# A feed-forward stage whose second summed weight unit gets a tile of its own, with three ring tiles taken in turn

**Trace summary.** One profiled execution on the slowest core, in us unless ns is written; L12 is line 12 of the kernel. 1 busy time (PEld: TensorE's weight loads), 2 busy tenths in 40 slices (PEclk: granted clock), 3 DMA queues, 4 the chain that ended last, 5 costly groups with the idle time before them and its releaser, 6 DMA issues.

```text
span 3268.4 us, 39620 instructions
## 1 busy us (share of the span) xinstructions
PE 3212.7 (98%) x16757; PEld 2741.0 (84%) x16757; DVE 2173.1 (66%) x1778; ACT 1384.7 (42%) x938; POOL 26.0 (1%) x24
## 2 busy tenths in 40 slices
PE   9999999999999999999999999999999999999998
PEld 8888888888888888888888888888888877777886
DVE  7566566667686666665465777764556888888456
ACT  4333555433344444443333443343333555555332
POOL 0000000000000000000000000000000000000000
PEclk9999999999999999999999999999999999999999
DMA  8645456677545555555645445654454777777663
GB/s 312 218 155 181 173 210 215 215 267 281 207 179 206 189 182 194 178 199 193 219 164 196 173 170 195 218 214 167 162 186 168 233 217 215 233 217 257 245 219 118
DMA packets 293467, 665.08 MB, mean 203 GB/s; under 512 B 11560, under 2 KB 17492, under 8 KB 282324
## 3 DMA queue, kind: packets, MB, share of 16 engines
q1 hardware_dynamic: 264720, 577.02, 50.5%
q10 hardware_dynamic: 18052, 65.13, 5.4%
q0 software_dynamic: 10560, 20.97, 3.6%
HBM read 638.43 MB, written 24.64 MB: 203 GB/s over the span
## 4 chain that ended last, share of the span: by engine, by line
PE 83%; DVE 7%; DMA 5%; issue 3%; ACT 2%; ACTq 0%; POOL 0%; DVEq 0%; POOLq 0%
PE ps L1226 42%; PE ps L1347 36%; PE ps L1221 4%; DMA wraw<-in_w 3%; DMA part_a<-in_w 2%; DVE wlo L2856 1%; PE ps L1351 1%; DVE wlo L1942 1%; ACT whi L1114 1%; DVE part_a L2006 1%; DVE tile_t L2006 0%; DMA wraw<-in_xattn_v 0%; DVE tok L2178 0%; DVE tok L2183 0%; ACT h_block L1124 0%
## 5 line engine op out<-in xcount | busy, mean ns | idle before, releaser
L1942 DVE TENSOR_TENSOR wlo<-wraw,whi 128x2048 fp32r<-128x2048 f32 x469 | 1062.3, 2277 | 542.5 <-ACT whi L717 535.2
L717 ACT ACTIVATE whi<-wraw 128x2048 fp32r<-128x2048 f32 x469 | 888.9, 1904 | 1133.3 <-PE ps L1226 612.7
L1226 PE MATMUL ps<-whi,act_hl 128*128 128x512 f32 x2128 | 661.8, 392 | 1.8 <-DVE wlo L1942 1.5
L1347 PE MATMUL ps<-act_hl,whi 128*128 128x512 f32 (+1 forms) x2656 | 612.4, 375 | 0.6 <-DVE m_k L2053 0.6
L1347 PEld LDWEIGHTS ps<-act_hl,whi 128*128 128x128 f32 x2656 | 475.3, 189 | 81.6 <-DVE m_k L2053 0.7
L1226 PEld LDWEIGHTS ps<-whi,act_hl 128*128 128x128 f32 x2128 | 396.1, 188 | 84.7 <-issue 1.9
L1226 PE MATMUL ps<-wlo,act_hl 128*128 128x512 f32 x1064 | 414.4, 389 | 0.0
L1347 PE MATMUL ps<-act_hl,wlo 128*128 128x256 f32 (+1 forms) x2416 | 337.6, 283 | 0.0
L1347 PEld LDWEIGHTS ps<-act_hl,wlo 128*128 128x128 f32 (+1 forms) x2416 | 321.3, 191 | 11.1
L1347 PE MATMUL ps<-whi,act_hl 128*128 128x512 f32 x928 | 287.0, 391 | 2.8 <-DVE h_block L2006 2.8
L1226 PE MATMUL ps<-whi,f_h 128*128 128x512 f32 x672 | 262.3, 390 | 1.8 <-DVE gate_t L2006 1.8
(11 more groups left out here) (360 smaller groups left out, 3256.3 us busy)
## 6 DMA issues: line engine op xcount, KB each, us to landing
wraw<-in_w_in SPq DMA_DIRECT2D x118, 1024.0 KB, 5.2
wraw<-in_w SPq DMA_DIRECT2D x112, 1024.0 KB, 5.7
wraw<-in_ffn_in SPq DMA_DIRECT2D x88, 1024.0 KB, 4.9
wraw<-laid_narrow_units SPq DMA_DIRECT2D x68, 1024.0 KB, 4.8
wraw<-in_ffn_out SPq DMA_DIRECT2D x44, 1024.0 KB, 5.1
wraw<-in_w_branch SPq DMA_DIRECT2D x16, 1024.0 KB, 5.1
wraw<-in_w_mix_out SPq DMA_DIRECT2D x16, 1024.0 KB, 7.3
wraw<-in_w_out SPq DMA_DIRECT2D x16, 1024.0 KB, 5.3
```

Source lines behind the costliest of these rows:

```text
L717: act.activation(whi[:, slot, k, c], wraw[:, slot, k, c], ACT.Copy).then_inc(hi_done, 1)
L1226: ins = pe.matmul(o, x, wk, start=first and n == 0, stop=stop and n == 2, skip_group_check=True)
L1347: return pe.matmul(o, left, right, start=start, stop=stop, skip_group_check=True)
L1942: dve.tensor_tensor(wlo[:, slot, k, c], wraw[:, slot, k, c], whi[:, slot, k, c].bitcast(F32), ALU.subtract).then_inc(lo_done, 1)
```

**Starting point.**

- time, three runs: 3262.05 us median (3260.14 to 3263.53)
- the profiled execution: 3270.19 us, its span 3268.4 us
- TensorE busy over the span: 3212.7 us (98%), granted clock 0.994
- blocks 1 to 10 of the changed stage: about 2571 to 3013 us, some 44.2 us each
- eleven stretches of 43 or 44 us from 2558 to 3040: five at granted clock 0.96, six at 1.00
- DMA engines' busy share in blocks 2 to 9: 0.75 to 0.76, 225 to 227 GB/s
- accumulating DMA of unit 5 (`part_a`), issue to landing: 10.6 to 11.9 us in the chain
- accumulating DMA of unit 8 (`wraw`), issue to landing: 9.2 to 9.9 us in the chain
- one matmul of 512 columns, start to start: 0.227 us (22 in 5 us)

**Task.**

```python
def swiglu_ffn(x, w1, w3, w2):
    return (jax.nn.silu(x @ w1) * (x @ w3)) @ w2
```

**Patch.** Unit 8's sum gets a tile `part_c`; its first term is loaded by SyncE once unit 8 of the block before is split, and GpSimd adds the second term as soon as that has landed, instead of waiting for the third sum. It loads 8 plain units per block where there were 7. Units 2, 3, 6, 9 and 11 take three ring tiles in turn. ScalarE copies the turned block before it rounds unit 8, not after. `h_block` moves, and the second layer's low parts `f_l2` move. At the start of the stage, the copy of the second half of block 0's up product moves ahead of unit 4's rounding, and unit 2 of block 1 waits for the read of those PSUM banks (`block0_read`) and not for the product that follows. At the end, the split of the second hidden block moves behind the loop.

```diff
--- before.py
+++ after.py
@@ -56,7 +56,8 @@
 UNITS = _n
 
 
-PARTS = ["a", "k0", "d", "b", "a", "k1", "a", "d", "k0", "a", "k1"]
+PARTS = ["a", "r", "r", "b", "a", "r", "a", "c", "r", "a", "r"]
+TURNS = (2, 3, 6, 9, 11)
 
 
 def part(i, j):
@@ -317,11 +318,13 @@
         f_g = place("f_g", Y1 + 24 * KB, [P, CB, T])
 
         part_a = [place(f"part_a{n}", X0 + 8 * n * KB, [P, CB, UNIT]) for n in range(2)]
-        part_in_ring = {"b": 3, "k1": 0, "k0": 1, "d": 2}
+        part_c = place("part_c", X0 + 24 * KB, [P, CB, UNIT])
+        part_in_ring = {"b": 3, "r0": 1, "r1": 2, "r2": 0}
         tile_t = [place(f"tile_t{n}", X0 + (16 + 2 * n) * KB, [P, UNIT]) for n in range(4)]
         first_t, v_t, w_t, fifth_t = tile_t
         mix_x = place("mix_x", X0 + 24 * KB, [P, 4, CB, P])
-        h_block = place("h_block", X0 + 24 * KB, [P, CB, T])
+        h_block = place("h_block", Y1 + 24 * KB, [P, CB, T])
+        f_l2 = [place(f"f_l2{n}", at, [P, CB, T], F32R) for n, at in ((0, Y1 + 8 * KB), (1, A0 + 4 * KB))]
         mix_h = place("mix_h", Y1, [P, 4, CB, P], F32R)
         mix_l = place("mix_l", Y1 + 8 * KB, [P, 4, CB, P], F32R)
         gate_t = place("gate_t", Y1 + 16 * KB, [P, NT, UNIT])
@@ -413,7 +416,7 @@
         silu_used = sem("silu_used")
         gate_used = sem("gate_used")
         hidden_ready = sem("hidden_ready")
-        part_in = {name: sem(f"part_in_{name}") for name in ("a0", "a1", "d", "b", "k0", "k1")}
+        part_in = {name: sem(f"part_in_{name}") for name in ("a0", "a1", "b", "c", "r0", "r1", "r2")}
         first_sum_in = sem("first_sum_in")
         second_sum_in = sem("second_sum_in")
         third_sum_made = sem("third_sum_made")
@@ -430,6 +433,7 @@
         hidden_turned = sem("hidden_turned")
         turned_copied = sem("turned_copied")
         block0_hidden = sem("block0_hidden")
+        block0_read = sem("block0_read")
         hidden_out = sem("hidden_out")
         stage_in = [sem(f"stage_in{n}") for n in range(2)]
         bias_made = sem("bias_made")
@@ -462,13 +466,16 @@
             t, r = ROW_AT[name]
             return pcol[:, t, r + c:r + c + n]
 
+        def turn_of(i, j):
+            return 5 * (i - 1) + TURNS.index(j)
+
         def part_name(i, j):
             name = PARTS[j - 1]
-            return f"a{i % 2}" if name == "a" else name
+            return f"a{i % 2}" if name == "a" else f"r{turn_of(i, j) % 3}" if name == "r" else name
 
         def part_raw(i, j):
-            name = PARTS[j - 1]
-            return part_a[i % 2][:, :, :] if name == "a" else wraw[:, part_in_ring[name]]
+            name = part_name(i, j)
+            return part_a[i % 2][:, :, :] if name[0] == "a" else part_c[:, :, :] if name == "c" else wraw[:, part_in_ring[name]]
 
         def flat(x):
             return x.rearrange("p (k t) -> p k t", k=CB)
@@ -663,31 +670,42 @@
             def load_part(i, j, mat, u):
                 sp.dma_start(part_raw(i, j), rows(mat, u * UNIT, i * UNIT)).then_inc(part_in[part_name(i, j)], 16)
 
+            ring = BASE["ffn2_in"]
+
+            def turn_free(i, j):
+
+                n = turn_of(i, j) - 3
+                if n < 0:
+                    sp.wait_ge(lo_done, ring + (5, 6, 8)[n + 3])
+                elif TURNS[n % 5] == 3:
+                    sp.wait_ge(third_sum_made, n // 5 + 1)
+                else:
+                    sp.wait_ge(lo_done, part(n // 5 + 1, TURNS[n % 5]))
+
             for i in range(1, FB):
-                ring = BASE["ffn2_in"]
                 sp.wait_ge(lo_done, part(i - 2, 10) if i > 2 else ring)
                 load_part(i, 1, gate, 0)
-                sp.wait_ge(lo_done, part(i - 1, 9) if i > 1 else ring + 5)
+                turn_free(i, 2)
                 load_part(i, 2, gate, 2)
-                sp.wait_ge(lo_done, part(i - 1, 8) if i > 1 else ring + 6)
-                load_part(i, 3, up, 1)
                 if i > 1:
                     sp.wait_ge(fourth_sum_made, i - 1)
                 else:
                     sp.wait_ge(lo_done, ring + 7)
                 load_part(i, 4, gate, 1)
-                sp.wait_ge(lo_done, part(i - 1, 11) if i > 1 else ring + 8)
-                load_part(i, 6, up, 2)
-                sp.wait_ge(lo_done, part(i, 2))
-                load_part(i, 9, gate, 3)
-                sp.wait_ge(lo_done, part(i, 6))
-                load_part(i, 11, up, 3)
+                if i > 1:
+                    sp.wait_ge(lo_done, part(i - 1, 8))
+                else:
+                    sp.wait_ge(mixes_ready, 1)
+                load_part(i, 8, up, 0)
+                for j, mat, u in ((3, up, 1), (6, up, 2), (9, gate, 3), (11, up, 3)):
+                    turn_free(i, j)
+                    load_part(i, j, mat, u)
             w.at("unit", 11 * (FB - 1))
             for cb in range(NB):
                 if cb == 0:
                     sp.wait_ge(fourth_sum_made, FB - 1)
                 else:
-                    sp.wait_ge(lo_done, part(FB - 1, (0, 11, 9, 8)[cb]))
+                    sp.wait_ge(lo_done, part(FB - 1, (0, 6, 9, 11)[cb]))
                 load(rows(down, 0, cb * UNIT))
             with sp.Fori(1, FB) as i, w.loop(i, 1, FB - 1, {"unit": 4}):
                 for cb in range(NB):
@@ -1148,8 +1166,8 @@
             act.wait_ge(conv_done, n + 1)
             act.activation(f_a[:, :, :], f_a[:, :, :], ACT.Silu).then_inc(silu_done, 1)
             hi_part(1, 3)
+            save_half(f_b, 2048, ring + 8)
             hi_part(1, 4)
-            save_half(f_b, 2048, ring + 8)
             for i in range(1, FB):
                 hi_part(i, 5)
                 if i == 1:
@@ -1162,9 +1180,9 @@
                 act.activation(first_t[:, :], ps[:, 0:UNIT], ACT.Copy).then_inc(first_copied, 1)
                 hi_part(i, 6)
                 hi_part(i, 7)
-                hi_part(i, 8)
                 if i > 1:
                     copy_turned(i - 1, (2, 4))
+                hi_part(i, 8)
                 hi_part(i, 9)
                 act.activation(fifth_t[:, :], ps[:, 5 * UNIT:6 * UNIT], ACT.Copy).then_inc(fifth_copied, 1)
                 hi_part(i, 10)
@@ -1626,7 +1644,7 @@
                 if i > 1:
                     pe.wait_ge(gates_read, 2 * (i - 1))
                 else:
-                    pe.wait_ge(silu_used, w.at("used"))
+                    pe.wait_ge(block0_read, 1)
                 part_products(both(2 * CB), (1, 6), (1, 6), ())
                 if i > 1:
                     pe.wait_ge(ups_read, 2 * (i - 1))
@@ -1648,6 +1666,8 @@
                 part_products(both(3 * CB), (3, 7), (), (3, 7))
 
             def ffn(first_of, by_tiles=False):
+                lows = f_l2 if by_tiles else f_l
+
                 def gate_up(first=False):
                     pe.wait_ge(conv_done, w.now("conv") + 1)
                     w.at("conv")
@@ -1685,7 +1705,7 @@
                             pe.wait_ge(conv_done, w.now("conv") + 1)
                         elif fresh and cb == 2:
                             pe.wait_ge(silu_used, w.at("used"))
-                        products(T_BLOCK, 1, f_h[parity], f_l[parity], cb * 1024, fresh=fresh, last=last)
+                        products(T_BLOCK, 1, f_h[parity], lows[parity], cb * 1024, fresh=fresh, last=last)
 
                 piece(True, False, 0)
                 with pe.Fori(0, FB // 2 - 1) as i, w.loop(i, 0, FB // 2 - 1, {"unit": 8, "hidden": 2}):
@@ -1702,7 +1722,7 @@
                         pe.wait_ge(lo_done, unit)
                         slot = (unit - 1) % SLOTS
                         for k in range(CB):
-                            for n, (wt, op) in enumerate(((whi, f_h[0]), (whi, f_l[0]), (wlo, f_h[0]))):
+                            for n, (wt, op) in enumerate(((whi, f_h[0]), (whi, lows[0]), (wlo, f_h[0]))):
                                 x = mm(ps[:, cb * 1024 + h * UNIT:cb * 1024 + h * UNIT + UNIT], op[:, k, h * P:h * P + P],
                                        wt[:, slot, k, :], False, k == CB - 1 and n == 2)
                         x.then_inc(unit_done if h else tile_done, 1)
@@ -1920,11 +1940,11 @@
         def _(pool):
 
             for i in range(1, FB):
-                second = rows(a["w3_2"][0], 0, i * UNIT)
+                up = a["w3_2"][0]
                 pool.wait_ge(lo_done, part(i, 1))
-                pool.dma_start(part_a[i % 2][:, :, :], second, accum_op=ALU.add).then_inc(first_sum_in, 16)
-                pool.wait_ge(third_sum_made, i)
-                pool.dma_start(part_raw(i, 8), second, accum_op=ALU.add).then_inc(second_sum_in, 16)
+                pool.dma_start(part_a[i % 2][:, :, :], rows(up, 0, i * UNIT), accum_op=ALU.add).then_inc(first_sum_in, 16)
+                pool.wait_ge(part_in["c"], 16 * i)
+                pool.dma_start(part_c[:, :, :], rows(up, UNIT, i * UNIT), accum_op=ALU.add).then_inc(second_sum_in, 16)
 
 
         @block.vector
@@ -2884,7 +2904,7 @@
                 p = n % 2
                 dve.wait_ge(stage_in[p], 16 * (n // 2 + 1))
```

(7 more changed lines are left out.)

**Forecast.** TensorE was taken to bound the changed stage, apart from its waits. Removing 17.5 us of waits and 8.6 us of lowered clock, 26.1 us, leaves 3236 us; 2 us for new waits gives 3238 us, 8 in 10 between 3231 and 3250.

**After the run.** New time over old: 0.9921, so faster.

The changed kernel takes 3238.70 us (median of four runs, 3237.80 to 3239.79); the kernel before took 3262.79 us beside it (3260.14 to 3263.95). The ratio is 0.9921, interval 0.9909 to 0.9934: 24.1 us faster.

What follows compares the result with a forecast made beforehand.

Steps and rivals of the forecast that it cites:

- 17.5 us of TensorE's waits: Changed stage: 12.9 us for ScalarE's copy in six inner blocks, 2.8 us at the start, 1.8 us at the end, all removed.
- 8.6 us of lowered clock: Changed stage: five of eleven stretches show clock 0.96 instead of 1.00, about 1.7 us lost in each, to be regained.
- 2 us for new waits: Allowance for small new waits, added to 3236 us to give 3238 us.
- The clock term: TensorE's longer waits also lower its clock: 4% of a 43 or 44 us stretch, about 1.7 us, 8.6 us in all.
- the start: Start of the stage: TensorE waits 2.8 us for block 0's product; after the change it needs only the PSUM read.
- the sum's early start: Inner blocks: unit 8's sum begun a block earlier, helping remove 12.9 us of waits for ScalarE's copy.
- the copy's earlier place: Inner blocks: ScalarE's copy of the turned block goes ahead of unit 8's sum, helping remove 12.9 us of waits.
- the end: End of the stage: TensorE waits 1.8 us for gate sums behind two splits; the change leaves one split less.
- The feared side: Accumulating DMAs share engines, unit 5's sum lands 9.5 us later, costing 49 us: 3285 us; chance of any slower result 0.04.
- The time that unit 5's low part has to spare: Next candidate to delay TensorE: unit 5's low part ended 5.8 us before TensorE began unit 5; expected to hold.

**Why the prediction was right.**

The main cause of the 24.1 us: before the change the two accumulating DMAs of a block, which add up its weight units 5 and 8, stood in series in a loop from one block to the next, 43.9 us a round (mean of nine) where TensorE needs 41.7 us a block. The second had to wait until VectorE had read unit 8's ring tile for another sum, the third. The sum's own tile, with its first term loaded early, lets the second transfer start 0.75 us behind the first, and TensorE sets the pace again: from the third round on a round takes 41.7 us. With the tile, both stage ends and the copy at its old place the kernel took 3237.5 us beside 3269.7 us before; with the copy's move as the only change 3265.2 us; with the whole change but unit 8's accumulating DMA held back until the third sum 3309.6 us beside 3267.8 us before, 49.3 us a round.

**The sum.** The forecast took 17.5 us of TensorE's waits and 8.6 us of lowered clock (five stretches at 1.7 us) off the time before, left 2 us for new waits and came to 3238 us; 3238.7 us was measured. The two profiled executions, set side by side (before's took 3270.2 us, more than its timed runs), show where it went. The marks are the end of block 0's last products (when it releases ScalarE), the first and the last turning (TensorE's transposes) of a hidden block, and the end of the span:

| | before | after | less | forecast by its terms |
|---|---|---|---|---|
| block 0's end to first turning | 2571.3 to 2630.3, 59.0 us | 2568.0 to 2622.2, 54.2 us | 4.8 us | 2.8 + 1.7 = 4.5 us |
| first turning to last | 2630.3 to 3027.0, 396.7 us | 2622.2 to 2995.6, 373.4 us | 23.3 us | 12.9 + 1.8 + 4 x 1.7 = 21.5 us |
| last turning to end of span | 241.4 us | 241.5 us | none | none |

No new wait came, so the 2 us left for them were not needed. The profiled pair moved 4.8 + 23.3 = 28.1 us in this stage, 2.0 us more than the 26.1 us of the sum; the medians moved 24.1 us, 2.0 us less. That 3238 us came within 1 us is therefore partly luck: the terms were read from an execution of 3270.2 us and taken off a median of 3262.1 us, and the 2 us for waits that never came filled the gap. The kernel before took 3262.8, 3269.7 and 3267.8 us in its three groups of runs, so the same change reads as 24 or as 32 us; what moves the kernel before was not tested.

**The clock term.** That a wait of 2.8 us costs 1.7 us more in lowered clock was read from stretches at 0.96. With the start alone put back the kernel had one such wait, its first stretch stood at 0.96 again, and it took 3242.4 us, 4.6 to 4.9 us above its neighbours: 2.8 + 1.7 = 4.5 us.

**Which part earns it.** The forecast took the sum's early start, the copy's earlier place, the start and the end as joint causes, and here it was too generous. The sum's tile alone, with the loads and ring turns that belong to it, carries the middle; the start is worth about 4.7 us; moving ScalarE's copy of the turned block ahead of unit 8's rounding adds nothing to the tile (3237.5 us without it); the split moved at the end adds nothing either (3237.8 us with it put back), since the 1.8 us wait there was VectorE running late from the same loop. The waits view named the copy, but the copy was only the last link: with it moved alone, TensorE waited 11.7 us for unit 8's low part where it had waited 12.9 us for the copy. The forecast had unit 8's sum begun a block earlier; that holds for the load of its first term only. The accumulating DMA starts 21.3 us ahead of unit 5's first product (2685.13 and 2706.44 us) where it started 3.2 us ahead (2715.56 and 2718.76 us), some 18 us earlier.

**The feared side.** The strongest way to a slower kernel was that two accumulating DMAs issued together delay unit 5's sum by 9.5 us and bring 3285 us. Unit 5's transfer got shorter instead, 8.6 us where it was 10.9 (medians), though the DMA share rose from 0.76 to 0.89. Unit 8's transfer did get long, 16.1 us where it was 9.4, but it has 23.1 us. The time that unit 5's low part has to spare, forecast to hold at 5.8 us, is 7.1 us.

**What I had wrong on the way.** Before the run with the copy's move alone I expected the 1.4 us that it takes out of the loop to shorten each block, 3251 us. The loop stayed at 43.9 us in the mean, and the kernel took 3265.2 us, since the store of the copied block now fell into the second transfer and made it 10.6 us (9.4 before). With the store sent later the transfer was 9.6 us, the loop 43.3 us and the kernel 3260.0 us beside 3267.8 us before, still short of the 3254 to 3259 us that I then expected.

**Open.** Why the held-back sum took 15.8 us and not 10.6, and why unit 5's transfer got shorter, was not tested apart. The tile, the early load of its first term and the three ring tiles taken in turn were together in every run; that they gain nothing without the early second transfer is shown, but not what each is worth.

**What to carry to other kernels.**

When a repeating stage is slower than its busiest engine, look in the chain of waits for two appearances of the same instruction one round apart and add up what lies between: if that loop is longer than the engine's own work, shorten or cut the loop, and expect the last wait named in it to move elsewhere when only that link is moved. Here the accumulating transfer needed a buffer that is free early more than it needed to be fast: 16.1 us with 23.1 us to land in is worth more than 9.4 us with TensorE's next block waiting behind it. The Trainium skill, "DMA: Bandwidth & Descriptors", rules for kernel authors, says that an accumulating DMA reads its destination and writes it later, so an access to the same bytes must be ordered by a semaphore. The changed kernel does so, awaiting the tile's first term before the second is added; no run here took that wait away.

**What the runs showed of the hardware.**

A wait's length alone does not tell whether the clock falls. In the kernel before a wait of 1.84 us was followed by stretches at 0.86 and 0.71; in the kernel before with ScalarE's copy moved ahead and its store left late, no stretch behind waits of 2.56 and 2.85 us fell below 1.00. A stretch's figure is a mean between the two levels, full speed (2.4 GHz) and 1.2 GHz: in single microseconds of the kernel before, the clock stands at 0.50 from 3015 to 3018 us and at 1.00 from 3019 us. TensorE's timeline of the kernel before (in brackets the idle time before, and what ended it):

```profile
3013.61 0.47 PE L1226 MATMUL ps<-whi,f_h 128*128 128x512 f32 x1 [1.84 <-DVE gate_t L2006]
```

Its stretches of 4 us there:

```profile
3012.00:3016.00 4.00, 2.38 (x8) 2.00 (x9) 3.93 (x4) 2.80 (x3) 0.00 (x0) 0.86 1.04 385
3016.00:3020.00 4.00, 4.00 (x14) 3.12 (x13) 3.93 (x5) 0.22 (x1) 0.00 (x0) 0.71 1.04 396
```

TensorE's timeline of the other kernel:

```profile
2811.35 0.50 PE L1353 MATMUL ps<-whi,mix_h 128*128 128x512 f32 x1 [2.56 <-DVE wlo L2862]
...
2899.36 0.50 PE L1353 MATMUL ps<-whi,mix_h 128*128 128x512 f32 x1 [2.85 <-DVE wlo L2862]
```

Its stretches that hold these two waits:

```profile
2777.00:2821.00 44.00, 41.44 (x187) 34.03 (x186) 34.95 (x23) 22.90 (x17) 2.57 (x2) 1.00 0.75 221
...
2865.00:2909.00 44.00, 41.15 (x185) 33.80 (x185) 34.68 (x23) 22.69 (x16) 2.58 (x2) 1.00 0.74 219
```

Where the clock falls it costs 0.14 x 4 + 0.29 x 4 = 1.7 us here, as behind the wait at the start. Five such falls, 8.6 us, were a third of the 26.1 us that the forecast took out of the stage, so a short wait of TensorE can cost more than its length, and the length does not say when.
